# Two model blocks in one kernel: the plain feed-forward blocks with weights stationary in gate and up

## The chip, the cores and the metric

One core of a Trainium2 chip. Its engines are TensorE (PE; its weight loads are listed apart as PEld), VectorE (DVE), ScalarE (ACT), GpSimd (POOL) and SyncE (SP, which issues most transfers). The metric is device time in microseconds of one launch, median of three runs.

## The reference, cut to what matters

x has 256 tokens of 1024 numbers, all float32. A first model of two layers (mixer, feed-forward; mixer, experts) is followed by a second of two layers, each of which is

```python
def swiglu_2(h, w_gu, w_down):                   # d 1024, d_ff 2816
    g, u = jnp.split(h @ w_gu, 2, axis=-1)
    return (jax.nn.silu(g) * u) @ w_down

x = x + 0.5 * swiglu_2(rmsnorm(x, ffn1_norm[l]), ffn1_w_gu[l], ffn1_w_down[l])
x = x + mix                                      # even or odd mixer of rmsnorm(x, ...)
x = x + 0.5 * swiglu_2(rmsnorm(x, ffn2_norm[l]), ffn2_w_gu[l], ffn2_w_down[l])
```

These four feed-forward blocks (block 1 to 4 here: ffn1 and ffn2 of layer 0, ffn1 and ffn2 of layer 1) are the *plain* ones. The feed-forward block and the experts of the first model aren't touched.

## The kernel before

**Precision.** Each matrix product of the blocks is made of three passes on numbers split in a high part (rounded to fp32r) and a low part (the rest): high x high, high x low, low x high (`passes`, L439). ScalarE writes `hi` from `raw` (`split_high`, L402), VectorE `lo = raw - hi` (`split_low`, L413), for the weights in units of 128 x 1024. `raw` has 12 buffers, `hi` and `lo` six each. A unit's split waits until TensorE has let go of the unit six before it (`unit_free`). The loads are issued by SP in order of the units and are ahead by the 12 buffers.

**Activations.** `aT` holds the normed x, transposed (model dimension on the partitions), also as high and low part. The norm's factor of each token isn't in it: `r_keep` (one column per token tile) is applied to silu's input and to the product, where tokens are on the partitions.

**A block** (`dense_ffn`, `ffn_steps`) walks d_ff in 11 steps of 256. A step g has gate and up (four weight units) and down (two), and down lags one step behind. In `pe_gate_up(t, ...)` the activations are stationary (128 tokens of tile t) and the weights move: 512 columns, gate's 256 beside up's 256, 8 k times three passes, so 24 matmuls into bank t. Then `silu_mul(t)` makes `hid` for that tile: silu on ScalarE (L654), product on VectorE (L664). Since down needs d_ff on the partitions, `pe_turn` transposes `hid` in four pieces into bank 2 (L675), and `hidT_split` makes its high and low part (L683, L685). `pe_down` has 24 matmuls of 512 columns into banks 4 to 7, which collect over the whole block.

**Order on TensorE** in a step: gate and up of tile 0, the turn of the step before, gate and up of tile 1, down of the step before. Tile 0's bank must be free (`hid` of the step before) at the start, tile 1's only at the turn. Two steps are one round of a hardware loop; the first two and the last two steps stand outside.

**Order at the ends.** At the start of a block ScalarE and VectorE have in a row: silu and product of tile 0, four splits (in block 1 two of them ahead of it), what is left `late` of the stage before (in block 1 the scaling of x by the final norm), `behind()` (tables for the mixers, blocks 1 and 3), then `silu_mul(1)`. At the end, `pe_downs_last` runs down in four tiles of 12 matmuls, with the turn of the last step in two halves between them (`last_turn`, L724). Then come two splits of the next stage's units, and `add_ffn` adds banks 4 and 5 to x; x of tile 0 is what the next stage's transposes (L942) read.

**Banks**: 0 and 1 gate and up, 2 the turn, 3 free in plain blocks, 4 to 7 down.

Of the kernel before, what the change touches and what calls it, by code (L numbers as in the profile page):

```python
# [104 lines left out]
def program(nc, io, out):  # L105
# [6 lines left out]
    def sb(name, shape, dt=F32):  # L112
        return nc.alloc_sbuf_tensor(name, shape, dt)
# [5 lines left out]
    def sem(name):  # L119
        return nc.alloc_semaphore(name)  # L120
# [558 lines left out]
    def hidT_split(u_before, g, lap):

        act.wait_ge(ffn["ev"].turned, g + 1 + 2 * lap)
        act.wait_ge(unit_free, u_before + 12 * lap)
        act.activation(hidT[0][:, :], psum[2][:, :], ACTF.Copy).then_inc(ffn["ev"].hi, 1)  # L683
        dve.wait_ge(ffn["ev"].hi, g + 1 + 2 * lap)
        dve.tensor_tensor(hidT[1][:, :], psum[2][:, :], hidT[0][:, :].bitcast(F32),  # L685
                          ALU.subtract).then_inc(ffn["ev"].lo, 1)

    def pe_down(u, g, lap, first=False):

        if first:  # L690
            PE.need(*(m for b in range(4, 8) for m in bank_mark[b]))
        pe.wait_ge(ffn["ev"].lo, g + 1 + 2 * lap)
# [403 lines left out]
    def dense_ffn(gate, up, down, turned, g=None, factor=1.0, aside=None, behind=lambda: None, awake=(0, 0)):  # L1096
# [2115 lines left out]
```

## Time and profile before

| | us |
|---|---|
| median of three runs | 2297.35 (2295.77 to 2300.26) |
| profiled execution | 2296.24 |
| its span, first to last instruction | 2294.9 |
| TensorE busy | 2239.4 (98%) |
| VectorE busy | 1686.2 (73%) |
| ScalarE busy | 1374.6 (60%) |
| matmuls | 10640, as many weight loads |
| mean granted TensorE clock | 0.998 |

The chain of work that ended last is 84% TensorE, 75% the passes of L439 alone; VectorE has 8%. Shares of busy time of TensorE mislead, since a matmul is listed with its whole passage (0.39 us at 512 columns) and the next one starts long before its end. The distance of two starts is what a matmul costs in a dense stream. Times in a timeline are microseconds from the start of the span.

### The profile page before, as it was taken

How to read it: one execution, taken by the hardware profiler on the slowest of the kernel's cores; microseconds unless marked ns; L12 is line 12 of the kernel's file. 1: busy time of each engine (PE TensorE's matmuls, PEld its weight loads, DVE VectorE, ACT ScalarE, POOL GpSimd, SP SyncE). 2: the span in 40 equal slices, each digit the busy share in tenths (PEclk: the TensorE clock that was granted, in tenths of full speed). 3: DMA queues.
4: the chain of work that ended last, by engine and by line, in shares of the span. 5: the costliest groups of instructions: out<-in, count | busy, mean ns of one | idle time of the engine just before them, and what ended most of it. 6: DMA issues, size and time to landing. Idle time of an engine off the chain costs nothing.

```text
span 2294.9 us, 34524 instructions
## 1 busy us (share of the span) xinstructions
PE 2239.4 (98%) x10640; PEld 1834.6 (80%) x10640; DVE 1686.2 (73%) x2225; ACT 1374.6 (60%) x2025; POOL 28.4 (1%) x58
## 2 busy tenths in 40 slices
PE   7999999998999999999999999999999999989999
PEld 5877887787888888888887788877888788868887
DVE  6877786868989999999999965576555655565554
ACT  4545444557787787777777754475544544556443
POOL 0000110000000000000000000000000000000000
PEclk9999999999999999999999999999999999999999
DMA  9866885848999999999999955553555555405661
GB/s 371 299 212 238 311 291 185 294 143 251 365 359 366 350 349 368 348 367 352 356 359 354 334 177 189 183 175 120 186 184 189 179 183 189 146 26 162 206 191 55
DMA packets 403951, 571.65 MB, mean 249 GB/s; under 512 B 27868, under 2 KB 324376, under 8 KB 403832
## 3 DMA queue, kind: packets, MB, share of 16 engines
q1 hardware_dynamic: 394424, 543.29, 70.3%
q0 software_dynamic: 6304, 22.62, 3.1%
q10 hardware_dynamic: 3104, 4.23, 0.5%
q8 instruction: 65, 1.06, 0.2%
q14 instruction: 54, 0.44, 0.1%
HBM read 568.99 MB, written 1.05 MB: 248 GB/s over the span
## 4 chain that ended last, share of the span: by engine, by line
PE 84%; DVE 8%; ACT 4%; issue 3%; DMA 1%; SPq 0%; ACTq 0%; DVEq 0%
PE bank L439 75%; DVE lo L413 2%; ACT hi L402 1%; PE bank L675 1%; DVE acc_sum L327 1%; PE bank L2890 1%; DMA raw<-w_in 1%; ACT aT_hi L102 1%; PE bank L3017 1%; ACT xn L102 1%; PE bank L2959 1%; DVE small L102 0%; DVE aT_lo L102 0%; DVE rope_tmp L102 0%; PE bank L497 0%
## 5 line engine op out<-in xcount | busy, mean ns | idle before, releaser
L413 DVE TENSOR_TENSOR lo<-raw,hi 128x1024 fp32r<-128x1024 f32 x966 | 1137.9, 1218 | 169.9 <-ACT hi L402 152.4
L402 ACT ACTIVATE hi<-raw 128x1024 fp32r<-128x1024 f32 x966 | 969.5, 1052 | 92.9 <-PE bank L439 85.1
L439 PE MATMUL bank<-hi,aT_hi 128*128 128x512 f32 (+1 forms) x1968 | 787.9, 400 | 8.4 <-DVE aT_lo L102 5.2
L439 PE MATMUL bank<-hi,aT_lo 128*128 128x512 f32 (+1 forms) x1968 | 766.8, 390 | 0.0
L439 PE MATMUL bank<-lo,aT_hi 128*128 128x512 f32 (+1 forms) x1968 | 764.9, 389 | 0.0
L439 PEld LDWEIGHTS bank<-hi,aT_hi 128*128 128x128 f32 x1968 | 369.8, 188 | 86.4 <-issue 9.0
L439 PEld LDWEIGHTS bank<-hi,aT_lo 128*128 128x128 f32 x1968 | 369.5, 188 | 78.4
L439 PEld LDWEIGHTS bank<-lo,aT_hi 128*128 128x128 f32 x1968 | 370.5, 188 | 72.5 <-issue 2.4
L439 PE MATMUL bank<-hi,hidT_hi 128*128 128x512 f32 x792 | 309.6, 391 | 0.9 <-DVE hidT_lo L2898 0.9
L439 PE MATMUL bank<-hi,hidT_lo 128*128 128x512 f32 x792 | 308.4, 389 | 0.0
L439 PE MATMUL bank<-lo,hidT_hi 128*128 128x512 f32 x792 | 308.3, 389 | 0.0
L439 PEld LDWEIGHTS bank<-hi,hidT_hi 128*128 128x128 f32 x792 | 148.7, 188 | 31.4 <-DVE hidT_lo L2898 1.2
L439 PEld LDWEIGHTS bank<-hi,hidT_lo 128*128 128x128 f32 x792 | 148.6, 188 | 31.1
L439 PEld LDWEIGHTS bank<-lo,hidT_hi 128*128 128x128 f32 x792 | 148.8, 188 | 30.3
L664 DVE SCALAR_TENSOR_TENSOR hid<-silu_g,r_keep,bank 128x256 f32<-128x256 f32 x88 | 41.9, 476 | 139.3 <-ACT silu_g L654 138.8
L654 ACT ACTIVATE silu_g<-bank,r_keep 128x256 f32<-128x256 f32 x88 | 41.4, 470 | 160.5 <-PE bank L439 160.4
L683 ACT ACTIVATE hidT_hi<-bank 128x512 fp32r<-128x512 f32 x50 | 29.9, 598 | 171.6 <-PE bank L675 171.6
L685 DVE TENSOR_TENSOR hidT_lo<-bank,hidT_hi 128x512 fp32r<-128x512 f32 x50 | 34.6, 691 | 120.6 <-ACT hidT_hi L683 120.6
L2878 ACT ACTIVATE silu_g<-bank 128x256 f32<-128x256 f32 x88 | 33.8, 385 | 113.1 <-PE bank L439 113.0
L327 DVE SCALAR_TENSOR_TENSOR acc_sum<-raw,c_cols,acc_sum 128x512 f32<-128x512 f32 x92 | 68.9, 749 | 9.6 <-DMA raw<-ada_units 7.2
L2896 ACT ACTIVATE hidT_hi<-bank 128x256 fp32r<-128x256 f32 x88 | 33.9, 386 | 52.5 <-PE bank L2890 52.5
L1159 DVE SCALAR_TENSOR_TENSOR acc_sum<-ada_slot,c_cols,acc_sum 128x512 f32<-128x512 f32 x70 | 52.6, 751 | 6.2 <-DMA ada_slot<-ada_units 3.9
(328 smaller groups left out, 1557.3 us busy)
## 6 DMA issues: line engine op xcount, KB each, us to landing
raw<-moe_w_gate SPq DMA_DIRECT2D x352, 256.0 KB
raw<-moe_w_up SPq DMA_DIRECT2D x352, 256.0 KB
raw<-moe_w_down SPq DMA_DIRECT2D x176, 512.0 KB
raw<-ffn_w_gu SPq DMA_DIRECT2D x352, 256.0 KB
raw<-ffn_w_down SPq DMA_DIRECT2D x110, 512.0 KB
raw<-ada_units SPq DMA_DIRECT2D x56, 512.0 KB
raw<-w_in SPq DMA_DIRECT2D x56, 512.0 KB
ada_slot<-ada_units POOLq DMA_DIRECT2D x40, 512.0 KB, 5.8
```

The source lines that it names most:

```text
L102: return self.did(op(*args, **kw))
L327: ins = dve.scalar_tensor_tensor(out=acc[:, :], in0=src, scalar=c, in1=acc[:, :], op0=ALU.mult, op1=ALU.add)
L402: act.activation(high, src, ACTF.Copy).then_inc(hi_done, passed[0] + 1)
L413: dve.tensor_tensor(low, src, high.bitcast(F32), ALU.subtract).then_inc(lo_done, n)
L439: ins = pe.matmul(bank, left[a], right[b], start=first and n == 0, stop=last and n == 2)
L654: act.activation(silu_g[:, t, :], psum[t][:, 0:STEP_F], ACTF.Silu, scale=scale(t) if scale else 1.0).then_inc(ffn["ev"].silu, 1)
L664: ins = dve.scalar_tensor_tensor(out=hid[:, t, :], in0=silu_g[:, t, :], scalar=weight(t), in1=up, op0=ALU.mult, op1=ALU.mult)
L683: act.activation(hidT[0][:, :], psum[2][:, :], ACTF.Copy).then_inc(ffn["ev"].hi, 1)
L685: dve.tensor_tensor(hidT[1][:, :], psum[2][:, :], hidT[0][:, :].bitcast(F32), ALU.subtract).then_inc(ffn["ev"].lo, 1)
L1159: ins = dve.scalar_tensor_tensor(out=acc[:, :], in0=src, scalar=c, in1=acc[:, :], op0=ALU.mult, op1=ALU.add)
L2878: act.activation(silu_g[:, g % 2, :], psum[g % 2][:, 0:STEP_F], ACTF.Silu).then_inc(ev.silu, 1)
L2896: act.activation(hidT[0][:, 0:S], psum[2][:, 0:S], ACTF.Copy).then_inc(ev.hi, 1)
```

## The change

In the four plain blocks all steps but the first are done another way (`wide_steps`; the first model's block goes on with `ffn_steps`).

- `aT_both` is one tile with the high and the low part of the activations, [128, 2, 8, 256]; `aT` are views of it.
- `pe_gate_up_wide`: the weights are stationary, 128 of the unit's 512 columns at a time (f = 0, 1 are gate, f = 2, 3 up), and the activations of both token tiles move. For each k and f a matmul of 512 columns (high weights; the high and the low part of the 256 tokens side by side) and one of 256 (low weights, high part) go to bank f. The result has d_ff on the partitions and two halves to be added.
- `wide_add`: ScalarE copies the upper half of each bank to `gu_sum`, VectorE adds the lower half. `wide_hidden`: VectorE multiplies by `r_row` (the norm's factors, now along the columns), silu on ScalarE, product on VectorE, and the high and low part for down are made from it directly. No turn.
- `r_row` is made once a block: two matmuls of ones with `r_diag` (identity times `r_keep`) into bank 6 and a copy.
- The first wide step of a block (`BANK_1_LATE`, `first_behind`) leaves slice 1 of its first unit until tile 1's `hid` has freed bank 1, and turns the first step's `hid` in bank 7 behind its second unit. `silu_mul(1)` of the first step now stands before `behind()`.
- The last step (`HALF_FIRST`) finishes slices 0 and 2 ahead of 1 and 3, and `wide_last` makes the hidden numbers in two halves. Splits of the next stage are asked for at two places at the block's end.

```diff
-    aT = [sb("aT_hi", [P, KD, S], F32R), sb("aT_lo", [P, KD, S], F32R)]
+    aT_both = sb("aT_both", [P, 2, KD, S], F32R)
+    aT = [aT_both[:, n, :, :] for n in range(2)]
...
+    EACH_UNIT = [(j, (0, 1, 2, 3)) for j in range(UNITS_GU)]
+    BANK_1_LATE = [(0, (0, 2, 3)), (0, (1,))] + EACH_UNIT[1:]
+    HALF_FIRST = EACH_UNIT[:2] + [(2, (0, 2)), (3, (0, 2)), (2, (1, 3)), (3, (1, 3))]
+    def pe_gate_up_wide(u, w, lap, order=EACH_UNIT, behind=lambda n, ins: None):
+        if w > 0:
+            pe.wait_ge(wide_sums, w + 2 * lap)
...
+            w_hi, w_lo = unit(u + j)
+            for kk in range(2):
+                k = 2 * j + kk
+                for f in fs:
+                    part = slice(f * P, (f + 1) * P)
+                    if k < KD - 1:
+                        pe.matmul(psum[f][:, :], w_hi[:, kk, part], aT_both[:, :, k, :], start=k == 0, stop=False)
+                    ins = pe.matmul(psum[f][:, 0:S], w_lo[:, kk, part], aT_both[:, 0, k, :], start=False, stop=False)
+                    if k == KD - 1:
+                        ins = pe.matmul(psum[f][:, :], w_hi[:, kk, part], aT_both[:, :, k, :], start=False, stop=True)
...
+            behind(n, ins)
+    def wide_add(u_end, w, lap):
+        act.wait_ge(unit_free, u_end + 12 * lap)
...
+        for f in range(4):
+            act.activation(gu_sum[:, f, :], psum[f][:, S:], ACTF.Copy).then_inc(wide_half, 1)
+        for f in range(4):
+            dve.wait_ge(wide_half, 4 * w + f + 1 + 8 * lap)
+            ins = dve.tensor_tensor(gu_sum[:, f, :], psum[f][:, 0:S], gu_sum[:, f, :], ALU.add)
+        ins.then_inc(wide_sums, 1)
+    def wide_hidden(u, w, lap):
+        dve.wait_ge(wide_sums, w + 1 + 2 * lap)
+        dve.tensor_tensor(gu_sum[:, :, :], gu_sum[:, :, :], r_row[:, :].unsqueeze(1).to_broadcast([P, 4, S]),
+                          ALU.mult).then_inc(wide_scaled, 1)
...
+        act.activation(gu_sum[:, 0:2, :], gu_sum[:, 0:2, :], ACTF.Silu).then_inc(wide_silu, 1)
...
+        dve.tensor_tensor(gu_sum[:, 2:4, :], gu_sum[:, 0:2, :], gu_sum[:, 2:4, :], ALU.mult).then_inc(wide_hid, 1)
+        look_ahead(1)
...
+        act.activation(hidT_of[0], gu_sum[:, 2:4, :], ACTF.Copy).then_inc(wide_hi, 1)
...
+        dve.tensor_tensor(hidT_of[1], gu_sum[:, 2:4, :], hidT_of[0].bitcast(F32), ALU.subtract).then_inc(wide_lo, 1)
...
+        def first_behind(n, ins):
+            if n == 0:
+                pe.wait_ge(ffn["ev"].hid, 2 * g0 + 2)
+            if n == 2:
+                PE.need(*bank_mark[6], *bank_mark[7], *chain["diag"])
+                pe_turn(g0, lap, 7)
+                for t in range(NT):
+                    ins = pe.matmul(psum[6][:, t * P:(t + 1) * P], ones_sq[:, :], r_diag[:, t, :], start=True, stop=True)
+                chain["row"] = PE.did(ins)
...
+        def step(u, w, lap, order=EACH_UNIT, behind=lambda n, ins: None):
+            pe_gate_up_wide(u, w, lap, order, behind)
+            wide_add(u - UNITS_D, w - 1, lap)
+            look_ahead(1)
+            wide_hidden(u, w - 1, lap)
+            look_ahead(1)
...
+        split_to(u0 + UNITS_GU + UNITS_GU)
+        run_late()
+        u = u0 + UNITS_GU
+        silu_mul(1, u, g0, lap, None, scale)
...
+        behind()
+        pe.wait_ge(ffn["ev"].hid, 2 * g0 + 1)
+        PE.need(*bank_mark[2], *bank_mark[3])
+        pe_gate_up_wide(u, w0, lap, BANK_1_LATE, first_behind)
...
+        step(u, w, lap, HALF_FIRST, last_behind)
+        u += UNITS_GU
+        look_ahead(UNITS_D)
+        ACT.need((wide_lo, w))
+        ready = [wide_last(0, chain["half"]), wide_last(1, (unit_free, u))]
+        ready = [wide_last_parts(f, ready[f], (unit_free, u + 1 + f)) for f in range(2)]
+        look_ahead(2)
+        pe.wait_ge(wide_lo, w)
+        pe_down_tile(u, 0, False)
+        pe_down_tile(u, 1, False)
+        mark0 = PE.did(pe_down_tile(u + UNITS_D, 0, True, [(m,) for m in ready]))
+        look_ahead(UNITS_D)
+        pe_down_tile(u + UNITS_D, 1, True)
```

VectorE at the start of block 1, before: tile 1's `hid` (the second L664) stands behind the final norm's scaling (`x_res<-xg`) and the tables.

```order
L664 SCALAR_TENSOR_TENSOR hid<-silu_g,r_keep,bank 128x256
L413 TENSOR_TENSOR lo<-raw,hi 128x1024 x2
L102 RECIPROCAL small<-small 128x2
L102 TENSOR_SCALAR x_res<-xg,small 128x1024 x2
L102 TENSOR_TENSOR tables_sb<-tables_sb,rows 128x128 x4
L102 TENSOR_TENSOR tables_sb<-rows 128x64 x2
L102 TENSOR_REDUCE lambdas<-tables_sb 128x2
L664 SCALAR_TENSOR_TENSOR hid<-silu_g,r_keep,bank 128x256
L413 TENSOR_TENSOR lo<-raw,hi 128x1024 x2
L685 TENSOR_TENSOR hidT_lo<-bank,hidT_hi 128x512
```

The same place on VectorE after (L670 is the product, L417 the split):

```order
L670 SCALAR_TENSOR_TENSOR hid<-silu_g,r_keep,bank 128x256
L417 TENSOR_TENSOR lo<-raw,hi 128x1024 x2
L102 RECIPROCAL small<-small 128x2
L102 TENSOR_SCALAR x_res<-xg,small 128x1024 x2
L670 SCALAR_TENSOR_TENSOR hid<-silu_g,r_keep,bank 128x256
L102 TENSOR_SCALAR r_diag<-tables_sb,r_keep 128x128 x2
L102 TENSOR_TENSOR tables_sb<-tables_sb,rows 128x128 x4
L102 TENSOR_TENSOR tables_sb<-rows 128x64 x2
L102 TENSOR_REDUCE lambdas<-tables_sb 128x2
L417 TENSOR_TENSOR lo<-raw,hi 128x1024 x2
```

The `hid` has moved ahead of the tables, not ahead of the splits and the scaling; `r_diag` is new.

VectorE at the end of block 1, before: the two halves of the last turn, two splits, the additions to x.

```order
L664 SCALAR_TENSOR_TENSOR hid<-silu_g,r_keep,bank 128x256
L102 TENSOR_TENSOR hidT_lo<-bank,hidT_hi 128x2x128
L734 TENSOR_TENSOR hidT_lo<-bank,hidT_hi 128x2x128
L413 TENSOR_TENSOR lo<-raw,hi 128x1024 x2
L102 SCALAR_TENSOR_TENSOR x_res<-bank,x_res 128x512 x2
```

The same place on VectorE after:

```order
L102 TENSOR_TENSOR gu_sum<-gu_sum,r_row 128x2x256
L102 TENSOR_TENSOR gu_sum<-gu_sum 128x256
L102 TENSOR_TENSOR hidT_lo<-gu_sum,hidT_hi 128x256 x2
L417 TENSOR_TENSOR lo<-raw,hi 128x1024 x4
L102 SCALAR_TENSOR_TENSOR x_res<-bank,x_res 128x512 x2
```

Four splits now stand between the last hidden half and the additions to x.

TensorE in the first wide step of a block, after, around the turn (L759) and the two matmuls for `r_row` (L956):

```order
L694 MATMUL bank<-aT_both,hi 128x512
L695 MATMUL bank<-aT_both,lo 128x256
L759 MATMUL bank<-tables_sb,hid 128x128 x4
L956 MATMUL bank<-r_diag,ones_sq 128x128 x2
L694 MATMUL bank<-aT_both,hi 128x512
L695 MATMUL bank<-aT_both,lo 128x256
```

In the later steps the pairs of L694 and L695 alone stand there, 32 of them, where 48 rows of L439 and the turn stood.

## Rows read from the trace of the kernel before

**Rows 1.** Windows: busy us (and instructions) by engine; PEclk; DMA share; GB/s.

```profile
1313.70:1503.70 190.00, 188.59 (x879) 155.45 (x878) 109.91 (x136) 92.61 (x124) 0.00 (x0) 1.00 0.56 181
...
2050.00:2060.00 10.00, 8.35 (x45) 6.52 (x44) 6.26 (x13) 4.58 (x13) 0.00 (x0) 0.83 0.00 0
```

**Rows 2.** Timeline (start, duration, engine, line): down's 24 matmuls, first and last.

```profile
1425.05 0.39 PE L439 MATMUL bank<-hi,hidT_hi 128*128 128x512 f32 x1
...
1430.26 0.39 PE L439 MATMUL bank<-hi,hidT_lo 128*128 128x512 f32 x1
```

**Rows 3.** Timeline: the turn in two neighbouring steps of block 1.

```profile
1419.12 0.60 PE L675 MATMUL bank<-tables_sb,hid 128*128 128x128 f32 x4
...
1435.93 0.60 PE L675 MATMUL bank<-tables_sb,hid 128*128 128x128 f32 x4
```

**Rows 4.** Timeline: 512 columns, then fifteen of 256 in the gather.

```profile
638.09 0.39 PE L439 MATMUL bank<-hi,aT_lo 128*128 128x512 f32 x1
638.31 0.28 PE L2959 MATMUL bank<-onehot,xn_hi 128*128 128x256 f32 x1
...
639.99 0.28 PE L2959 MATMUL bank<-onehot,xn_hi 128*128 128x256 f32 x1
```

**Rows 5.** Timeline: a half turn at the end of block 1.

```profile
1494.98 0.38 PE L724 MATMUL bank<-tables_sb,hid 128*128 128x128 f32 x2
...
1495.43 0.39 PE L439 MATMUL bank<-lo,hidT_hi 128*128 128x512 f32 x1
```

**Rows 6.** Timeline: steps of 256 columns that read a bank, VectorE and ScalarE.

```profile
1304.12 0.42 DVE L2882 TENSOR_TENSOR hid<-silu_g,bank 128x256 f32<-128x256 f32 x1
...
1305.07 0.38 ACT L2896 ACTIVATE hidT_hi<-bank 128x256 fp32r<-128x256 f32 x1 [1.00 <-PE bank L2890]
```

**Rows 7.** The page's costliest groups: the splits on VectorE and ScalarE.

```profile
L413 DVE TENSOR_TENSOR lo<-raw,hi 128x1024 fp32r<-128x1024 f32 x966 | 1137.9, 1218 | 169.9 <-ACT hi L402 152.4
L402 ACT ACTIVATE hi<-raw 128x1024 fp32r<-128x1024 f32 x966 | 969.5, 1052 | 92.9 <-PE bank L439 85.1
```

**Rows 8.** Timeline: start of block 1's second step, TensorE and VectorE.

```profile
1328.96 0.50 PE L439 MATMUL bank<-hi,aT_hi 128*128 128x512 f32 x1 [0.31 <-DVE hid L664]
...
1331.79 1.42 DVE L102 TENSOR_SCALAR x_res<-xg,small 128x1024 f32<-128x1024 f32 x2
...
1334.52 0.47 DVE L664 SCALAR_TENSOR_TENSOR hid<-silu_g,r_keep,bank 128x256 f32<-128x256 f32 x1
```

**Rows 9.** Timeline: the same place in blocks 2, 3 and 4.

```profile
1621.30 4.63 DVE L413 TENSOR_TENSOR lo<-raw,hi 128x1024 fp32r<-128x1024 f32 x4 [0.41 <-ACT hi L402]
1625.85 0.48 DVE L664 SCALAR_TENSOR_TENSOR hid<-silu_g,r_keep,bank 128x256 f32<-128x256 f32 x1
...
1623.42 0.39 PE L439 MATMUL bank<-hi,aT_hi 128*128 128x512 f32 x1
...
1814.85 1.98 DVE L102 TENSOR_TENSOR tables_sb<-tables_sb,rows 128x64 f32<-128x64 f32 x16
...
1816.93 0.44 DVE L664 SCALAR_TENSOR_TENSOR hid<-silu_g,r_keep,bank 128x256 f32<-128x256 f32 x1
...
1811.67 0.47 PE L439 MATMUL bank<-hi,aT_hi 128*128 128x512 f32 x1 [0.35 <-DVE lo L413]
...
2119.75 0.47 DVE L664 SCALAR_TENSOR_TENSOR hid<-silu_g,r_keep,bank 128x256 f32<-128x256 f32 x1
...
2116.58 0.47 PE L439 MATMUL bank<-hi,aT_hi 128*128 128x512 f32 x1 [0.37 <-DVE lo L413]
```

**Rows 10.** Timeline: end of block 1, from the last hidden half to x.

```profile
1498.39 0.38 ACT L732 ACTIVATE hidT_hi<-bank 128x256 fp32r<-128x256 f32 x1 [2.60 <-PE bank L724]
...
1499.75 2.36 DVE L413 TENSOR_TENSOR lo<-raw,hi 128x1024 fp32r<-128x1024 f32 x2 [0.52 <-ACT hi L402]
1502.03 1.41 DVE L102 SCALAR_TENSOR_TENSOR x_res<-bank,x_res 128x512 f32<-128x512 f32 x2
...
1503.66 1.03 PE L942 MATMUL bank<-tables_sb,x_res 128*128 128x128 f32 x8
```

More of the change, by code:

```diff
@@ L175, in program @@
     mla_sq = [over(f"mla_sq{i}", [P, 1024], at_aT, 8192 * i + 4096) for i in range(2)]
+    gu_sum = over("gu_sum", [P, 4, S], at_qkT, 8192)
+    r_row = over("r_row", [P, S], at_xn)
+    r_diag = over("r_diag", [P, NT, P], at_xn, 1024)
     oaT = [over("oaT_hi", [P, 4, S], at_qkT, 0, F32R), over("oaT_lo", [P, 4, S], at_qkT, 4096, F32R)]
@@ new lines, in program @@
+    hidT_of = [v[:, :].rearrange("p (f s) -> p f s", f=2) for v in hidT]
+    def wide_add(u_end, w, lap):
+        act.wait_ge(unit_free, u_end + 12 * lap)
+        if w > 0:
+            act.wait_ge(wide_lo, w + 2 * lap)
+        for f in range(4):
[4 more added lines that the diff above has]
+        ins.then_inc(wide_sums, 1)
@@ new lines, in wide_last @@
+    def wide_last(f, mark):
+        two = gu_sum[:, :, :].rearrange("p (z f) s -> p z f s", z=2)[:, :, f, :]
+        for z in range(2):
+            bank = psum[2 * z + f]
+            a = ACT.run([mark], act.activation, gu_sum[:, 2 * z + f, :], bank[:, S:], ACTF.Copy)
+            a = DVE.run([a], dve.tensor_tensor, gu_sum[:, 2 * z + f, :], bank[:, 0:S], gu_sum[:, 2 * z + f, :], ALU.add)
+        a = DVE.run([a], dve.tensor_tensor, two, two, r_row[:, :].unsqueeze(1).to_broadcast([P, 2, S]), ALU.mult)
+        b = ACT.run([a], act.activation, gu_sum[:, f, :], gu_sum[:, f, :], ACTF.Silu)
+        return DVE.run([b], dve.tensor_tensor, gu_sum[:, 2 + f, :], gu_sum[:, f, :], gu_sum[:, 2 + f, :], ALU.mult)
@@ L670, in pe_turn, with wide_last_parts @@
+    def wide_last_parts(f, mark, free):
+        h = ACT.run([mark, free], act.activation, hidT_of[0][:, f, :], gu_sum[:, 2 + f, :], ACTF.Copy)
+        return DVE.run([h], dve.tensor_tensor, hidT_of[1][:, f, :], gu_sum[:, 2 + f, :], hidT_of[0][:, f, :].bitcast(F32),
+                       ALU.subtract)
+    def pe_turn(g, lap, bank=2):
         pe.wait_ge(ffn["ev"].hid, 2 * g + 2 + 4 * lap)
@@ L701, in pe_down, with pe_down_tile @@
             ins.then_inc(unit_free, 1)
-    def pe_down_tile(u, t, last):
+    def pe_down_tile(u, t, last, marks=((), ())):
         for f in range(2):
+            PE.need(*marks[f])
             if t == 0:
@@ L1101, in dense_ffn @@
         scale = (lambda t: r_keep[:, t:t + 1]) if g is None else None
-        marks = ffn_steps(turned, scale=scale, final=final, aside=aside, dense=True, behind=behind, awake=awake[0])
+        if aside:
+            marks = ffn_steps(turned, scale=scale, final=final, aside=aside, dense=True, behind=behind, awake=awake[0])
+        else:
+            marks = wide_steps(turned, scale, behind, awake[0])
         stay_awake(awake[1], 1)
@@ L1105, in dense_ffn @@
             add_ffn(0, half, marks[0], g, factor)
-        for b in range(3):
+        for b in range(3 if aside else 4):
             bank_mark[b] = (x_mark[0],)
```

69 lines of the change are left out of this document (61 added, 8 removed).

## The prediction

> **What bounds the kernel now.** I first read the stages by window: in the first plain block TensorE is busy for 188.59 of 190 us at full granted clock, while the DMA engines are at 0.56 [rows 1]. So inside a block only TensorE's stream counts. Then I read the timeline of that stream. The 24 matmuls of a down group run from 1425.05 to 1430.26, which is 5.21 us over 23 intervals: one 128x512 matmul takes 0.2265 us of the stream [rows 2]. (The 0.39 us beside each is its whole passage; matmuls overlap, so starts are what to read.) The same transposes of two neighbouring steps start at 1419.12 and 1435.93, so a step lasts 16.81 us [rows 3]. Its 72 matmuls of 512 columns need 72 x 0.2265 = 16.31; the other 0.50 is the turn: four transposes and the refilling of the stream behind them. Nobody else ends a wait there. The profiled execution took 2296.24 us (span 2294.9), 1.1 below the median of 2297.35; the sum is made against it, and the forecast adds the 1.1 back.
>
> **1. Gate and up.** Before, 48 matmuls of 512 columns a step: 10.87 us. After, for each of 8 k and 4 slices of 128 weight columns one matmul of 512 columns (both tokens' high and low part) and one of 256: 32 pairs. The columns are the same 24,576, but the instructions are 64 instead of 48. What does one of 256 columns cost? In the gather of the expert stage fifteen such matmuls start from 638.31 to 639.99: 14 intervals of 0.120 us, and the 512 ahead of them at 638.09 gives its place up after 0.22, so mixing the sizes costs nothing extra there [rows 4]. From 0.2265 and 0.120 each instruction has some 0.0135 us beyond its columns (256 columns more cost 0.1065; 0.120 less that is 0.0135). A step's gate and up becomes 32 x 0.3465 = 11.09 us, **0.216 more**. Ten of the eleven steps of a block change: 10 x 0.216 x 4 blocks = **+8.6 us**.
>
> Here a rule can be weighed against the rows. The rows say 0.0135 us per instruction [rows 2, 4]. The Trainium skill, TensorE: Matmul & The Clock Gate, section Back-to-back issue gap, gives N/2.4 + 2.5 ns at full clock, so only 0.0025 us each. By it the sixteen more would cost 0.04 us a step, and the sum would be 7.0 us lower. The trace disagrees (226.5 ns at 512 where that rule has 215.8), so I go by the rows.
>
> **2. The turns.** Nine of the ten turns of a block go (the first stays, in bank 7): 9 x 0.50. The two half turns of the end go too: from the first one's start at 1494.98 to the second matmul behind it at 1495.43 are 0.45 us, less one matmul's 0.2265: 0.22 each [rows 5]. Together 4.94 a block, **-19.8 us**. Added for that: two small matmuls with `r_diag` a block. No such row here; they cost at least two transposes' share (0.50 / 4 each) and at most two of 512 columns, 0.25 to 0.45. I take 0.3, nearest the transposes, which have the same 128x128 form: **+1.2 us**. Steady step after: 11.09 + 5.44 = 16.53 instead of 16.81.
>
> **3. Sums and halves, hidden in the steady step.** I walk one step from the end of gate and up (0). TensorE goes on to down for 5.44 us, then wants banks 0 to 3 back. ScalarE copies four half banks at 0.38 [rows 6], VectorE adds behind each at 0.42 [rows 6]: last sum at about 0.2 + 4 x 0.39 + 0.5 = 2.3. Slack 3.1 us. Then VectorE has one split (1.22 [rows 7]), the scaling (1024 wide, at most 1.22 like L413), a product and a subtraction, ScalarE a split (1.05 [rows 7]), silu and copy: the hidden halves are ready at about 9, needed at 16.5. Totals of a step: ScalarE 6 x 1.05 + 4 x 0.39 + two of 512 columns, some 9.2 us; VectorE 6 x 1.22 + 4 x 0.42 + 1.22 + two of 512, some 11.5. Both are below 16.5. Cost nothing; if the cover were gone, all 2.3 us would show in each of 40 steps.
>
> **4. The start of each block: a wait moves forward.** Before, the second step begins with token tile 0 (bank 0) and needs bank 1 only after 24 matmuls. After, it runs six pairs (2.08 us), then waits for `hid` of tile 1, since slice 1 goes to bank 1. On VectorE that `hid` stands behind four splits, and in the first block behind the final norm's scaling as well. Its times by the rows:
> - Block 1: first matmul 1328.96, bank 1 wanted at 1331.13 (2.08, and 0.09 for the refill behind its first wait). The scaling runs 1331.79 to 1333.21; the new order has `hid` right behind it, so until 1333.6; TensorE resumes at 1333.66 [rows 8]. Stall 2.5, with a refill of 0.09: 2.6.
> - Block 2: 1623.42 + 2.08 = 1625.50; `hid` ends at 1625.85 + 0.48. Stall and refill 1.0 [rows 9].
> - Block 3: 1811.67 + 2.17 = 1813.84; the splits let `hid` start at 1814.85 (the tables now stand behind it): resume 1815.38. 1.6 [rows 9].
> - Block 4: 2116.58 + 2.17 = 2118.75; `hid` ends at 2120.22: 1.6 [rows 9].
>
> Sum **+6.8 us**. In return an old wait goes. Before, the turn waited for the same `hid`, behind the tables: done at 1334.99 where the turn was due at 1328.96 + 5.53 = 1334.49 [rows 8], and at 1817.37 against 1817.20 [rows 9]; with signalling **-0.8 us**.
>
> **5. The end of each block: two more splits ahead of x.** Let 0 be the end of the last gate and up. TensorE's four down tiles end at 10.87 in both orders. Before, ScalarE's last hidden half at h = 1498.39 is followed by two splits, VectorE's pair starts at h + 1.36, and the additions to x start at 1502.03, h + 3.64, and take 1.41. The transposes of x start at 1503.66, just where the stream of down ends [rows 10]. After, the last hidden half can only be written when down has let go of its buffer: h = 5.44 + 0.2 = 5.65. Behind it now stand four splits (the order in the section on the change shows it). Four take 4.63 from first start to last end, some 4.55 to the next start [rows 9]: additions at 5.65 + 1.36 + 4.55 = 11.56, end 12.97, transposes at 13.05 instead of 10.87. That is 2.2 us, and what follows hangs on x. It holds for the three blocks that have a stage behind them: **+6.6 us**. In the last one there is nothing to split.
> The split of the last step by halves (`HALF_FIRST`) does its work: the second half is ready at 6.5, wanted at 6.8. Cost nothing, with 0.3 us to spare; if it were late, a few tenths a block.
>
> **Sum:** 8.6 - 19.8 + 1.2 + 6.8 - 0.8 + 6.6 = **+2.6 us**: 2298.8 for the profiled one, 2300 against the median. Matmuls and turns give 10.0 us; the two ends of the blocks take 12.6.
>
> **The one cost that no row shows** is the moving operand of the wide matmul, read from two places 8 KB apart (`aT_both[:, :, k, :]`). From below: nothing, not a gain either, as every stream of 512 in the rows has 0.2265 from one place. From above: it behaves as two matmuls of 256, 0.240 instead of 0.2265 [rows 2, 4], 1280 x 0.0135 = 17.3 us. I take 0, since each half is a contiguous run as long as the rows' own of 256.
>
> **Rivals.**
> - **The stalls of 4 and 5 are hidden** (VectorE's splits come earlier, or the next stage has slack for the delay). Against it: [rows 9] show VectorE's four splits back to back, and behind the block's end `x_res` leads straight to the transposes [rows 10]. Both gone: 2300 - 13.4 = 2286.6; half gone: 2293.
> - **An instruction costs less than 0.0135 when it alternates with a longer one.** The mechanism here: the shorter matmul's weight load would be covered by the longer one. In rows the 512 just ahead of a 256 did take 0.22 [rows 4]. All free: 2300 - 8.6 = 2291.4. The rule of the Trainium skill weighed in item 1 (TensorE: Matmul & The Clock Gate, Back-to-back issue gap) has nearly this.
> - **Two places cost (the other side).** Place: every wide matmul. It decides from 0.0036 us each (4.6 us in all). Half of the bound: 2309; all: 2317.
> - **The granted clock falls** behind the new idle of 2.2 to 2.6 us. Now TensorE idles there for 0.35 and 0.37 us [rows 9], and the clock of the block is 1.00; in the odd mixer a stretch of 10 us has 0.83 [rows 1], that is 3.4 us at the lower level (1.2 GHz instead of 2.4), 1.7 us lost. One to three such: 2302 to 2305.
> - The change not doing what it says isn't likely: the order shows the 64 matmuls and no turn in the loop.
>
> **Chances.** The sum as worked out, 2296 to 2304: 0.50. Stalls hidden in part or whole, 2286 to 2294: 0.15. Cheaper instructions, 2291 to 2294: 0.05. Two places cost, 2305 to 2317: 0.15. Clock, 2302 to 2306: 0.15. The range of 8 in 10 reaches into the middles of the outer cases: 2289.5 to 2310. A measurement of this kernel can tell about 0.2% from no change, 4.6 us. Below 2292.8 lie most of the first rival and part of the second: 0.15. Above 2301.9 lie the two slow rivals and a seventh of the main case: 0.36. Same: 0.49.
>
> **What would show it.** In the new profile: spacing of the loop's matmuls of 0.2265 and 0.120 and a step of 16.53 us (a wider 512 is the two-place cost; a waiting TensorE at the loop's head means item 3 is wrong). TensorE idle 0.9 to 2.5 us before its seventh wide pair of each block, released by `hid`. x added some 2.2 us later at the ends of blocks 1 to 3, behind four splits. The prediction is wrong at its root if a step isn't between 16.4 and 16.7 us.

## The result, and the profile after

| | before | after |
|---|---|---|
| median of five runs, us | 2298.61 | 2311.74 |
| lowest to highest | 2295.77 to 2300.26 | 2309.88 to 2315.35 |
| profiled execution (span) | 2296.24 (2294.9) | 2315.35 (2313.8) |
| mean granted clock of it | 0.998 | 0.995 |

The change costs 13.1 us: ratio 1.0064, 95% interval 1.0053 to 1.0075. The forecast was 2300 with a range of 2289.5 to 2310; the time lies above it.

**Where the time went.** I laid the two timelines of TensorE side by side, at the first 512-column matmul behind the transposes of token tile 1 of each stage (and the first or last matmul at the ends). The last column is the stretch that ends at its row; those of the four blocks are bold:

| place | before | after | later by | in this stretch |
|---|---|---|---|---|
| block 1's first matmul | 1313.78 | 1316.29 | 2.5 | |
| the mixer behind block 1 | 1509.13 | 1516.96 | 7.8 | **+5.3** |
| block 2 | 1615.15 | 1624.80 | 9.7 | +1.8 |
| block 3 | 1802.87 | 1817.12 | 14.3 | **+4.6** |
| the mixer behind block 3 | 1991.52 | 2009.86 | 18.3 | **+4.1** |
| block 4 | 2107.77 | 2125.11 | 17.3 | -1.0 |
| last matmul | 2290.42 | 2309.25 | 18.8 | **+1.5** |

The four blocks take 15.5 us more. The other 3.3 lie in code that is the same in both. The profile of after is the longest of its five runs, and in its unchanged stages the granted clock is low for 3.4 us at four places (from 525.6, 1307.3, 1580.3 and 2082.1 us on), in that of before at two (from 2051.8 and 2065.4 on).

**The steady step.** Timeline of TensorE in after, start of one step of block 1, and below the start of its down group and of the next step (start, duration, engine, line):

```profile
1418.71 0.39 PE L694 MATMUL bank<-aT_both,hi 128*128 128x512 f32 x1
1418.94 0.28 PE L695 MATMUL bank<-aT_both,lo 128*128 128x256 f32 x1
1419.05 0.40 PE L694 MATMUL bank<-aT_both,hi 128*128 128x512 f32 x1
1419.29 0.28 PE L695 MATMUL bank<-aT_both,lo 128*128 128x256 f32 x1
1419.40 0.40 PE L694 MATMUL bank<-aT_both,hi 128*128 128x512 f32 x1
1419.64 0.28 PE L695 MATMUL bank<-aT_both,lo 128*128 128x256 f32 x1
...
1430.00 0.40 PE L443 MATMUL bank<-hi,hidT_hi 128*128 128x512 f32 x1
...
1435.47 0.39 PE L694 MATMUL bank<-aT_both,hi 128*128 128x512 f32 x1
```

A step takes 1435.47 - 1418.71 = 16.76 us, where I had 16.53; before it was 16.81 [rows 3]. Gate and up take 11.29 instead of 11.09, down 5.47 instead of 5.44. The first 512 of the step, which stands behind another 512, gives its place up after 0.23; the two behind a 256 that are shown take 0.23 and 0.24. In block 1 from 1350 to 1492 us, from the same starts at a resolution of 1 ns: a 512 behind a 256 has a median of 0.236 us (265 of them, 0.232 to 0.242), a 256 behind a 512 one of 0.117. The pair is 0.353, where 0.2265 + 0.120 are 0.3465. **Two neighbours of unequal size cost 0.0065 more than each size among its own.** It isn't that the two write the same bank one behind the other: the 512s of the last k stand behind a 256 of their own bank and take 0.2356 in the mean (32 of them), the others stand behind one of another bank and take 0.2365 (233).

**What should have told me.** In [rows 4] I read the 512 ahead of the 256s. The same gather, run once more at 1037 us, has 512s behind it, and there the trace of before had the answer (timeline of TensorE, before):

```profile
1038.85 0.28 PE L2959 MATMUL bank<-onehot,xn_lo 128*128 128x256 f32 x1
1038.97 0.40 PE L439 MATMUL bank<-hi,hidT_hi 128*128 128x512 f32 x1
1039.20 0.40 PE L439 MATMUL bank<-lo,hidT_hi 128*128 128x512 f32 x1
1039.43 0.39 PE L439 MATMUL bank<-hi,hidT_lo 128*128 128x512 f32 x1
1039.66 0.40 PE L439 MATMUL bank<-hi,hidT_hi 128*128 128x512 f32 x1
1039.90 0.39 PE L439 MATMUL bank<-lo,hidT_hi 128*128 128x512 f32 x1
1040.13 0.39 PE L439 MATMUL bank<-hi,hidT_lo 128*128 128x512 f32 x1
```

Five 512s take 1040.13 - 1038.97 = 1.16 us instead of 1.13; at 1 ns their distances are 233, 236, 229, 232 and 231 ns, and 226 to 227 from the sixth on. So the stream of 512s is back at its own pace only after five of them. In the change each narrow matmul starts this again. The 512 of [rows 4], ahead of the 256s, takes 227 at 1 ns, so it isn't a cheaper one; the first 256 behind it is, with 113 instead of 120.

**The sums, hidden.** ScalarE and VectorE behind the end of the same gate and up (down starts at 1430.00), and, from the step before (down from 1413.25), the last product of the chain:

```profile
1420.79 0.68 DVE L732 TENSOR_TENSOR hidT_lo<-gu_sum,hidT_hi 128x512 fp32r<-128x512 f32 x1
...
1430.29 1.21 ACT L711 ACTIVATE gu_sum<-bank 128x256 f32<-128x256 f32 x4 [1.84 <-PE bank L697]
1430.71 1.42 DVE L714 TENSOR_TENSOR gu_sum<-bank,gu_sum 128x256 f32<-128x256 f32 x4 [1.00 <-ACT gu_sum L711]
```

The last sum ends at 1432.13, 2.1 us behind the start of down; TensorE wants the banks at 5.47. The hidden halves are ready at 1421.47, 8.2 behind the start of down, and wanted at 16.8. Item 3 holds, with its 2.3 and 9.

**The two waits at the ends of a block.** TensorE's waits from 1300 us on (engine, line waited for: us in total, times, longest):

```profile
PE bank L1116 <- DVE x_res L102: 6.2, 3, 2.1
PE bank L694 <- DVE hid L670: 6.1, 5, 2.3
```

Start of block 1 in after: the `hid` of tile 1, TensorE's seventh pair, the turn and the two small products. The counterpart is [rows 8]:

```profile
1331.46 0.50 PE L694 MATMUL bank<-aT_both,hi 128*128 128x512 f32 x1 [0.33 <-DVE hid L670]
...
1335.61 0.47 DVE L670 SCALAR_TENSOR_TENSOR hid<-silu_g,r_keep,bank 128x256 f32<-128x256 f32 x1
...
1336.14 0.51 PE L694 MATMUL bank<-aT_both,hi 128*128 128x512 f32 x1 [2.30 <-DVE hid L670]
...
1339.78 0.60 PE L759 MATMUL bank<-tables_sb,hid 128*128 128x128 f32 x4
1340.22 0.61 PE L956 MATMUL bank<-r_diag,ones_sq 128*128 128x128 f32 x4
```

End of block 1 in after, from the last hidden half to the transposes of both tiles. The counterpart is [rows 10]:

```profile
1503.15 0.42 DVE L102 TENSOR_TENSOR hidT_lo<-gu_sum,hidT_hi 128x256 fp32r<-128x256 f32 x1 [0.99 <-ACT hidT_hi L102]
...
1504.11 4.63 DVE L417 TENSOR_TENSOR lo<-raw,hi 128x1024 fp32r<-128x1024 f32 x4 [0.53 <-ACT hi L406]
...
1508.65 1.41 DVE L102 SCALAR_TENSOR_TENSOR x_res<-bank,x_res 128x512 f32<-128x512 f32 x2
1510.12 1.09 PE L1116 MATMUL bank<-tables_sb,x_res 128*128 128x128 f32 x8 [2.06 <-DVE x_res L102]
...
1511.75 0.48 PE L443 MATMUL bank<-hi,aT_both 128*128 128x512 f32 x1 [0.54 <-DVE aT_both L102]
...
1516.17 1.04 PE L1116 MATMUL bank<-tables_sb,x_res 128*128 128x128 f32 x8
```

The four splits and the 2.06 us of idle are as forecast. New is what follows: the twelve matmuls from 1511.75 on take until 1516.17, 4.42 us, where twelve are 2.72 in a dense stream. The windows of 10 us from the end of the stream of down in blocks 1, 2 and 3 show why (TensorE busy, instructions, granted clock, DMA share, GB/s):

```profile
1507.90:1517.90 10.00, 7.40 (x33) 0.83 0.66 231
1807.83:1817.83 10.00, 7.22 (x32) 0.83 0.54 187
2001.44:2011.44 10.00, 7.93 (x36) 0.83 0.41 136
```

All three have the clock at 0.83, that is 3.4 us at the lower of its two levels (1.2 GHz instead of 2.4). In the one profile of before the same three windows have 1.00.

### The profile page after: what moved, and what is told of

It reads as the page before. It is cut to its first block, busy times and chain, and to the rows that moved or that the text cites. A ratio compares the mean times of both kernels' runs of the same rounds, so it can differ in the third digit from the quotient of the medians.

```text
span 2313.8 us, 35671 instructions
## 1 busy us (share of the span) xinstructions
PE 2247.1 (97%) x11136; PEld 1859.5 (80%) x11136; DVE 1780.4 (77%) x2401; ACT 1409.3 (61%) x2153; POOL 28.4 (1%) x58
## 4 chain that ended last, share of the span: by engine, by line
PE 82%; DVE 9%; ACT 4%; issue 3%; DMA 1%; SPq 0%; ACTq 0%; DVEq 0%
PE bank L443 56%; PE bank L694 11%; PE bank L695 6%; DVE lo L417 3%; PE bank L697 2%; ACT hi L406 1%; DVE acc_sum L331 1%; PE bank L3067 1%; DMA raw<-w_in 1%; PE bank L3194 1%; DMA raw<-ada_units 1%; DVE x_res L102 1%; PE bank L3136 0%; DVE small L102 0%; ACT aT_both L102 0%
## 5 line engine op out<-in xcount | busy, mean ns | idle before, releaser
L417 DVE TENSOR_TENSOR lo<-raw,hi 128x1024 fp32r<-128x1024 f32 x966 | 1139.5, 1217 | 249.9 <-ACT hi L406 244.2
L443 PE MATMUL bank<-hi,aT_both 128*128 128x512 f32 (+1 forms) x2656 | 881.8, 398 | 8.3 <-DVE aT_both L102 6.2
L443 PEld LDWEIGHTS bank<-hi,aT_both 128*128 128x128 f32 x2656 | 501.1, 189 | 116.0 <-DVE aT_both L102 7.9
L443 PE MATMUL bank<-lo,aT_both 128*128 128x512 f32 (+1 forms) x1328 | 518.0, 390 | 0.0
L694 PE MATMUL bank<-aT_both,hi 128*128 128x512 f32 x1120 | 398.4, 399 | 6.8 <-DVE hid L670 6.1
L695 PE MATMUL bank<-aT_both,lo 128*128 128x256 f32 x1280 | 352.2, 281 | 0.0
L443 PEld LDWEIGHTS bank<-lo,aT_both 128*128 128x128 f32 x1328 | 251.7, 190 | 49.0 <-issue 2.4
L694 PEld LDWEIGHTS bank<-aT_both,hi 128*128 128x128 f32 x1120 | 210.4, 188 | 60.1 <-DVE hid L670 7.5
L695 PEld LDWEIGHTS bank<-aT_both,lo 128*128 128x128 f32 x1280 | 241.9, 189 | 3.7
L711 ACT ACTIVATE gu_sum<-bank 128x256 f32<-128x256 f32 x144 | 43.7, 390 | 63.5 <-PE bank L697 63.5
L714 DVE TENSOR_TENSOR gu_sum<-bank,gu_sum 128x256 f32<-128x256 f32 x144 | 51.0, 416 | 33.5 <-ACT gu_sum L711 33.5
```

The lines of the kernel that those rows point to most:

```text
L417: dve.tensor_tensor(low, src, high.bitcast(F32), ALU.subtract).then_inc(lo_done, n)
L443: ins = pe.matmul(bank, left[a], right[b], start=first and n == 0, stop=last and n == 2)
L694: pe.matmul(psum[f][:, :], w_hi[:, kk, part], aT_both[:, :, k, :], start=k == 0, stop=False)
L695: ins = pe.matmul(psum[f][:, 0:S], w_lo[:, kk, part], aT_both[:, 0, k, :], start=False, stop=False)
L711: act.activation(gu_sum[:, f, :], psum[f][:, S:], ACTF.Copy).then_inc(wide_half, 1)
L714: ins = dve.tensor_tensor(gu_sum[:, f, :], psum[f][:, 0:S], gu_sum[:, f, :], ALU.add)
```

## Experiments

Three theories were left to tell apart, and the terms 4 and 5 to be confirmed. **A**: a 512 behind a shorter matmul is slower. **B**: the moving operand in two places is slower (the rival with a chance of 0.15). **C**: the idle at the ends of the blocks, besides its own length, is followed by the lower clock. The kernel before gave 2297.26 (14 runs) on the chip of the first four runs, and 2297.79 (17 runs) on that of the next four.

### The changed kernel again

No edit.

> The changed kernel once more, as it stands, beside the others on one chip. Median expected 2311 to 2313. The loop's step 16.76 us again (gate and up 11.29, down 5.47). If the dips of the granted clock behind the three idle ends (at 1512, 1812 and 2004 us of the first profile) come from the idle that the change makes, they are there again, each in the first matmuls behind the transposes of x. If they are scattered like those at 525, 1307, 1580 and 2082, they lie elsewhere this time.

Measured: 2310.80 (2309.10 to 2314.17), ratio 1.0063 [1.0049, 1.0076]. Gate and up 11.29 again. In this profile only the end of block 2 has the low clock (window 1802.38 to 1812.38: 0.83), those of blocks 1 and 3 have 1.00. So the dip (the stretch of 3.4 us at the lower clock) is no fixed part of the end; it comes at some of them.

The two profiles are of the same program, so the price of a dip can be read from them. End of block 1 without one, the same twelve matmuls:

```profile
1509.17 0.47 PE L443 MATMUL bank<-hi,aT_both 128*128 128x512 f32 x1 [0.54 <-DVE aT_both L102]
...
1510.76 1.41 DVE L102 SCALAR_TENSOR_TENSOR x_res<-bank,x_res 128x512 f32<-128x512 f32 x2
...
1512.22 0.98 PE L1116 MATMUL bank<-tables_sb,x_res 128*128 128x128 f32 x7
```

They end in a short wait for x of tile 1, and the transposes start 3.05 us behind the first of them, against 4.42 with the dip. **So the dip costs 1.37 us here, not 1.7.** By the starts of the same matmuls in the profiles of this kernel and of the next one, the dips at the ends of block 1 cost 1.4, those of block 2 1.5, those of block 3 0.7 and 1.4: 1.3 in the mean, 3.6 in the three of the first profile.

### The operand in one place

```diff
-    aT_both = sb("aT_both", [P, 2, KD, S], F32R)
-    aT = [aT_both[:, n, :, :] for n in range(2)]
+    aT_both = sb("aT_both", [P, KD, 2, S], F32R)
+    aT = [aT_both[:, :, n, :] for n in range(2)]
```

(and `aT_both[:, k, :, :]` and `aT_both[:, k, 0, :]` in the matmuls; the mixer's buffers that lie over it are moved along)

> aT_both as [128, 8, 2, 256]: the wide matmul's 512 moving columns lie in one run instead of two places 8 KB apart; nothing else changes. Theory A (what costs is a 512 behind a 256, 0.232 to 0.241 instead of 0.2265): gate and up of a step stay at 11.29, the time within 1 us of the changed kernel. Rival B (two places cost): gate and up fall to 11.09, the step to 16.55, the time by 40 x 0.2 = 8 us.

Measured: 2311.25 (2309.69 to 2314.99), ratio 1.0063 [1.0049, 1.0076]. Mean gate and up of the 36 steps: 11.289 us, in the changed kernel 11.289. **B is out**: two places cost nothing. The changed kernel alone had a hint of it, the first wide matmul of a step in 0.227 us.

### Runs of four, in the order of sizes

These lines take the place of the loop over f:

```diff
+                for wide in (not kk, bool(kk)):
+                    for f in fs:
+                        part = slice(f * P, (f + 1) * P)
+                        if wide:
+                            ins = pe.matmul(psum[f][:, :], w_hi[:, kk, part], aT_both[:, :, k, :], ...)
+                        else:
+                            ins = pe.matmul(psum[f][:, 0:S], w_lo[:, kk, part], aT_both[:, 0, k, :], ...)
```

> The same 32 + 32 matmuls of a step in another order: wide of k 0, narrow of k 0, narrow of k 1, wide of k 1, wide of k 2 and so on, each four in a row. 4 changes from 256 to 512 a step instead of 31. Theory A: behind a run of 256s the five next 512s take together 0.028 us more (rows of the kernel before behind the gather show 233, 236, 228, 233, 231 ns), so gate and up cost 11.09 + 4 x 0.028 = 11.20, or 0.09 less than now; 40 steps: 3.6 us less than the changed kernel. Rival B (two places): no change, 11.29. A third case, each of 32 wide matmuls costs more whatever stands ahead: no change either.

Measured: 2306.54 (2305.39 to 2308.30), ratio 1.0041 [1.0027, 1.0055]; 4.3 under the changed kernel of the same chip. TensorE's timeline in a step, runs put together (the duration is from the first start to the last end):

```profile
1421.53 1.12 PE L697 MATMUL bank<-aT_both,lo 128*128 128x256 f32 x8
1422.48 2.00 PE L695 MATMUL bank<-aT_both,hi 128*128 128x512 f32 x8
1424.32 1.11 PE L697 MATMUL bank<-aT_both,lo 128*128 128x256 f32 x8
```

Eight wide ones take 1424.32 - 1422.48 = 1.84 us, where 8 x 0.2265 = 1.81. Single distances: 234, 236, 228, 233, 231, 226, 227, 227 ns, within 1 ns the numbers behind the gather. The first 256 behind a 512 takes 113 instead of 120. Gate and up are 11.171 in the mean (expected 11.20), and down, which no longer stands behind an alternation, 5.444 instead of 5.461. **A holds, in size too.**

### Two splits fewer ahead of x

```diff
         mark0 = PE.did(pe_down_tile(u + UNITS_D, 0, True, [(m,) for m in ready]))
-        look_ahead(UNITS_D)
         pe_down_tile(u + UNITS_D, 1, True)
```

> Of the four splits that stand ahead of the additions to x at the end of a block, the last two are left to the next stage, as before the change. My term 5: the wait of 2.1 us for x goes at three ends, 6.2 us. Theory C (the idle also lowers the granted clock of the twelve matmuls behind the transposes, which take 4.4 instead of 2.7 us): these twelve take 2.7 again, so 3 x (2.1 + 1.3) = 10 us less than the changed kernel, 2301 to 2302, and no dip at 1510, 1810 and 2004. Rival: the two splits are then late in the next stage and it waits for them, 2 x 1.2 a stage: no gain.

Measured: 2302.30 (2300.42 to 2304.50, ten runs), ratio 1.0021 [1.0012, 1.0031]; 8.5 under the changed kernel. End of block 1 in its timeline:

```profile
1502.44 2.36 DVE L417 TENSOR_TENSOR lo<-raw,hi 128x1024 fp32r<-128x1024 f32 x2 [0.52 <-ACT hi L406]
1504.72 1.41 DVE L102 SCALAR_TENSOR_TENSOR x_res<-bank,x_res 128x512 f32<-128x512 f32 x2
...
1506.23 1.05 PE L1115 MATMUL bank<-tables_sb,x_res 128*128 128x128 f32 x8
```

x is ready when the stream of down ends, the wait for it is gone from the list, and all three windows have the clock at 1.00. The rival took only crumbs: one wait of 0.18 us for a split a stage. The wait itself was 6.2; the other 2.3 are more than it, which speaks for C. The expectation was 10, from a dip at all three ends.

### Slice 1 two units late

```diff
-    BANK_1_LATE = [(0, (0, 2, 3)), (0, (1,))] + EACH_UNIT[1:]
+    BANK_1_LATE = [(0, (0, 2, 3)), (1, (0, 2, 3)), (0, (1,)), (1, (1,))] + EACH_UNIT[2:]
```

(the wait for `hid` stands behind the second piece, the turn behind the fourth)

> In the first wide step of a block slice 1 is left out for two units instead of one, so bank 1 is wanted after twelve pairs (4.24 us) instead of six (2.12); the turn stays where it was. My term 4: in blocks 2 to 4 the waits for hid of tile 1 (1.0 to 1.6 us) go, in block 1 some 0.2 of the 2.3 us is left. That is 5.5 us less than the changed kernel: 2305 to 2306. Rival: the first unit is let go of 2.1 us later, the splits behind it come late, and the step stalls there instead: no gain.

Measured: 2305.94 (2303.61 to 2309.75), ratio 1.0039 [1.0026, 1.0052]; 4.9 under the changed kernel of the other chip. Of the 6.1 us of waits for `hid` 0.5 are left, 0.18 at this place in block 1 (timeline of TensorE):

```profile
1332.83 0.50 PE L694 MATMUL bank<-aT_both,hi 128*128 128x512 f32 x1 [0.18 <-DVE hid L670]
```

Term 4 is confirmed, and no split comes late for it.

### The idle filled

32 small bf16 matmuls of no use stand between the last down matmul and the transposes:

```diff
-        stay_awake(awake[1], 1)
+        stay_awake(awake[1] if aside or final else 32, 1)
```

> The changed kernel with 32 small bf16 matmuls of no use between the last down matmul and the transposes of x at the end of blocks 1 to 3 (some 1.9 us, in the idle of 2.1). The wait for x stays, its idle is filled. Theory C (the idle is what lets the granted clock fall behind it; in five profiles so far it fell at 6 of 12 such ends, and at none of the 3 ends of the kernel without the idle): no lower clock behind the three ends; 1.5 ends of 1.7 us are got back, 1 to 3 us less than the changed kernel. Rival: the dips have nothing to do with the idle: no change, or dips at these ends again.

Measured: median 2310.58, mean 2309.2 of six runs (2304.88 to 2311.62), ratio 1.0051 [1.0038, 1.0063]. Two of the six lie at 2304.88 and 2305.75, under every run of the changed kernel (2309.10 at the lowest); the other four lie among them. The end of block 1 in its timeline:

```profile
1505.45 1.96 PE L1249 MATMUL bank<-ident_bf 128*128 128x128 bf16 x32
...
1507.68 1.09 PE L1116 MATMUL bank<-tables_sb,x_res 128*128 128x128 f32 x8 [0.27 <-DVE x_res L102]
```

and the three windows behind the ends of down (TensorE busy, instructions, granted clock, DMA share, GB/s):

```profile
1505.22:1515.22 10.00, 9.15 (x71) 1.00 0.69 237
1803.56:1813.56 10.00, 9.03 (x71) 1.00 0.59 195
1995.56:2005.56 10.00, 9.15 (x71) 1.00 0.43 141
```

The wait is as long as before the edit, the clock stays up at all three. By time alone this run would be weak, the medians differ by 0.2 (the means by 2.0). Its three ends alone are weak too: the runs of four had none of three with the idle in place. With the windows of all profiles it looks different. Granted clock in the 10 us behind the end of down, blocks 1, 2 and 3:

| kernel | idle of 2.1 us | block 1 | block 2 | block 3 |
|---|---|---|---|---|
| changed, first profile | yes | 0.83 | 0.83 | 0.83 |
| changed, again | yes | 1.00 | 0.83 | 1.00 |
| operand in one place | yes | 0.83 | 1.00 | 0.83 |
| runs of four | yes | 1.00 | 1.00 | 1.00 |
| slice 1 late | yes | 0.83 | 1.00 | 0.83 |
| 384 columns (below) | yes | 0.83 | 0.83 | 1.00 |
| before | no | 1.00 | 1.00 | 1.00 |
| two splits fewer | no | 1.00 | 1.00 | 1.00 |
| idle filled | filled | 1.00 | 1.00 | 1.00 |
| the two combinations below | no | 1.00 | 1.00 | 1.00 |

**C holds as a matter of frequency**: 10 of 18 ends with the idle have the dip, none of the 15 without it. A dip costs 1.3 us in the mean (above), so 10/18 x 3 x 1.3 = 2.2 us a launch. What decides between two ends that look alike isn't shown.

The mean granted clocks of all launches say the same. The kernels with the idle have 0.9959 (25 launches of four kernels), the changed kernels without it or with it filled 0.9972 (32 launches). In stretches of 3.4 us at the lower clock that is 5.6 a launch against 3.8, so 1.8 more (standard error 0.4), where 10/18 x 3 is 1.7. The kernel before has 0.9969 (31 launches), 4.2 stretches; its one profile, with two whole ones, is among the lighter, and the ends of its blocks were seen only there.

Two things bound what the idle explains. Dips also stand at places that no edit here touches (around 1307 and 1580 us in most profiles of the changed kernels). And the idle of 0.7 to 2.3 us that the change makes at the starts of the blocks was followed by a dip at one of 24 places in six profiles (block 1 in the profile with the idle filled, from 1333.2 us on, 1.0 behind the wait's end).

### The three edits together, and longer runs

The first kernel has the three edits (runs of four, two splits fewer, slice 1 late). In the second, the steady steps also go through their units two by two:

```diff
+            for pair in range(2):
+                for wide in (not pair, bool(pair)):
+                    for j in (2 * pair, 2 * pair + 1):
...
+                        if wide == bool(pair):
+                            ins.then_inc(unit_free, 1)
```

> The three edits together: runs of four in the order of sizes (snake), two splits fewer ahead of x (end), slice 1 two units late (start). Each acts at another place. If they add: 4.5 (measured) + 8.5 (measured) + 5.5 (expected) less than the changed kernel, 2292 to 2293, 0.2% under the kernel before. The steady step 16.61 us instead of before's 16.81.

> As the one with the three edits, but the units of a steady step go two by two: sixteen wide matmuls, sixteen narrow, sixteen narrow, sixteen wide. One change from 256 to 512 a step instead of four. Theory A: gate and up of a step 32 x 0.2265 + 32 x 0.120 + 0.028 - 0.007 = 11.11 instead of 11.17; 36 steps: 2.2 us less than the one with the three edits, 2290. Rival: units are held twice as long, the splits come late, and TensorE waits for them at the head of a step: slower than the one with the three edits.

Measured: the three edits 2292.23 (2291.46 to 2297.16, ten runs), ratio 0.9982 [0.9973, 0.9991]. With runs of sixteen **2290.12** (2286.35 to 2293.17, six runs), ratio 0.9969 [0.9958, 0.9981]. The edits add: 4.3 + 8.5 + 4.9 = 17.7, and 2310.8 - 2292.2 = 18.6 (the two medians are of two chips, whose kernels before differ by 0.5). One step of the second one's timeline, from the narrow run to down's first and the next step's first matmul:

```profile
1431.32 4.00 PE L698 MATMUL bank<-aT_both,lo 128*128 128x256 f32 x32
1435.15 3.82 PE L696 MATMUL bank<-aT_both,hi 128*128 128x512 f32 x16
1438.80 0.39 PE L443 MATMUL bank<-hi,hidT_hi 128*128 128x512 f32 x1
...
1444.24 3.79 PE L696 MATMUL bank<-aT_both,hi 128*128 128x512 f32 x16
```

32 narrow ones take 3.83 us, 0.120 each. The sixteen wide ones behind them take 1438.80 - 1435.15 = 3.65 us, the sixteen behind down 3.63 (the next narrow one starts at 1447.87). Gate and up 11.122 in the mean, expected 11.11; units held longer make nobody wait. The kernel is 7.7 us under the one before, and 21 under the changed one.

### 384 columns instead of 256

The edit stands on the kernel with the operand in one place; the narrow matmul takes 128 columns of the low part along:

```diff
-                    ins = pe.matmul(psum[f][:, 0:S], w_lo[:, kk, part], aT_both[:, k, 0, :], ...)
+                    ins = pe.matmul(psum[f][:, 0:S + P], w_lo[:, kk, part],
+                                    aT_both[:, k, :, :].rearrange("p n s -> p (n s)")[:, 0:S + P], ...)
```

> A measurement of the disputed cost, with aT_both contiguous: the narrow matmul takes 384 columns instead of 256 (the high part of the 256 tokens and the low part of 128 of them; it adds a low x low product that the reference doesn't need, and leaves nothing out). 384 columns alone should take 0.2265 - 128 x 0.1065 / 256 = 0.173 us, a pair without any extra 0.400, gate and up of a step 12.79, the step 18.25. If a 512 pays for any shorter matmul ahead of it as it does for one of 256 (0.0065 a pair, net), gate and up are 13.00. If the extra is gone at 384: 12.79. If it shrinks with the difference in size: 12.9.

Measured: gate and up 13.026 in the mean, the whole 2380.20 (one run). Timeline of TensorE:

```profile
1431.20 0.39 PE L694 MATMUL bank<-aT_both,hi 128*128 128x512 f32 x1
1431.43 0.34 PE L695 MATMUL bank<-aT_both,lo 128*128 128x384 f32 x1
1431.61 0.40 PE L694 MATMUL bank<-aT_both,hi 128*128 128x512 f32 x1
```

A pair takes 0.407 instead of 0.400: 0.007 more, as with 256. The 0.400 holds an estimate, 0.173 for 384 columns from the prices of 256 and 512; no run has 384s among their own. The part that needs none is the 512: 0.231 to 0.232 behind a 384, 0.236 behind a 256, 0.2265 behind a 512. So a 512 pays for any shorter one ahead of it that was tried, and whether the extra of a pair shrinks at 384 isn't settled. Behind the turn of before (128 columns) and the refill of 314 ns, nine 512s take 225 to 236 ns. The inner reason stays open.

## Why the prediction failed, point by point

**Item 1, gate and up: the step that failed.** It said 32 pairs at 0.2265 + 0.120 and "mixing the sizes costs nothing extra there". I had looked at the 512 ahead of the 256s and at nothing behind them. Each pair is 0.353, gate and up +0.42 a step instead of +0.216, and the first ones of down another 0.01 to 0.02. Over 40 steps this is 16.8 + 0.6 instead of 8.6: **8.8 us missed**. The one rival on alternating sizes had it with the wrong sign (a cheaper instruction). My root condition, a step between 16.4 and 16.7, was missed by 0.06.

The rule of the Trainium skill weighed there (TensorE: Matmul & The Clock Gate, Back-to-back issue gap) would have come out further off: the runs have 0.2265 for 512 columns in a stream of its own and 0.236 behind a 256, where it gives 0.2158. The prediction left out that the section gives this rule for a single matmul; for a stream it states about 131 ns at 512 columns, and no stream of 512 here comes near that.

**Item 2, the turns: right.** The step got 16.81 - 16.76 = 0.05 shorter although gate and up and down got 0.42 + 0.01 longer, so the turn was worth 0.48 to 0.50. Some 0.05 of that 0.50 was the slow start of nine 512s behind the refill. The two products with `r_diag` take 0.45 a block (from L759 to the next pair 0.80 us, before from L675 to the next matmul 0.35, and 0.41 at the two turns behind an old wait, which item 4 has) instead of 0.3: 0.6 us in all. The trace has four matmuls for the two (L956 above), 0.11 us each.

**Item 3, the sums: right**, with the times shown above.

**Item 4, the starts: right.** Block 1 was to wait 2.5; TensorE idles for 2.30, and the seventh pair starts 2.46 us after its place in the stream; the list has 6.1 us in all, 0.33 of it old [rows 8]; the kernel without the stalls gained 4.9, where 5.5 were expected.

**Item 5, the ends: the wait right, a consequence left out of the sum.** Three idles of 2.06 to 2.07 us; the transposes start 2.22 us behind the end of the stream of down, forecast 2.2. But the clock behind them was a rival with a chance of its own, beside the sum, when it was a consequence of the sum's own term: if there is an idle, there is at times a dip. It belonged into the sum with its frequency, **2.2 us**. The length I gave it, 3.4 us at the lower level, is what the runs showed; the price of 1.7 each was too high, since part of it falls where TensorE waits anyway (0.7 to 1.5, 1.3 in the mean).

**The two-place rival: out.** It cost nothing, and its 0.15 of chance had led the eye away from the neighbour in size, which has the same size of effect. 2309 and 2317 would have been near the result for a reason that isn't there.

**Sum corrected:** 2.6 + 8.8 + 0.6 + 2.2 = 14.2, against 13.1 and 13.5 measured on two chips. With the three dips of the first profile instead of the mean it is 2.6 + 8.8 + 0.6 + 3.6 = 15.6, against the 15.5 that its four blocks took more. The range was too narrow since it held no case in which two of the costs came together: item 1's extra and a few dips.

**What it would have taken.** The idea of the change, 0.50 a step for the turn against 0.216 for more instructions, is sound: with the sizes in runs, the two splits back in their place and slice 1 later it gives 0.3% instead of costing 0.6%.

## What to carry to other kernels

Price an instruction by its neighbours, too: look in the trace for the same pair in the same order, ahead and behind, and if a stream must mix sizes, let each size run as long as the buffers allow. When a change puts work ahead of an addition that the next stage hangs on, ask what that work is needed for; of the four splits here two were wanted only at 1512 us, where x was wanted at 1506 (end of block 1 with two splits fewer). And an idle that a sum contains carries its follow-up cost on the clock inside the sum, not beside it.

## What the hardware showed that I hadn't expected

- A 512-column fp32r matmul behind a run of 256s doesn't cost its 0.2265 us at once: the first five take 233, 236, 228, 233 and 231 ns, 0.028 us more in all, within 1 ns alike behind the gather of before and in the runs of four and of sixteen. The first 256 behind a 512 takes 113 instead of 120. Behind four transposes of 128 columns and the refill it is nine 512s, with 225 to 236 ns.
- In strict alternation the extra is 0.0065 us a pair at 256 columns; at 384 it is 0.007 if 384 columns by themselves cost the 0.173 us estimated from the other two sizes.
- A moving operand of two runs of 256 columns, 8 KB apart, is as fast as one of 512 (11.289 us for a step's 64 matmuls either way).
- An idle of 2.1 us on TensorE was followed by 3.4 us at the lower clock at 10 of 18 places, in the same kernel now at one end and now at another; with 32 small matmuls in it, or without the idle, at none of 15. It cost 0.7 to 1.5 us. Idles of 0.7 to 2.3 us at the starts of the blocks had it at 1 of 24.
